# Loading x and the first weight slab in pieces on two queues, and starting the first product with two of its eight k

## What was changed

The first load of constants is the identity alone. SyncE's queue now has: the identity, x quarters 0, 1 and 2, the last quarter of slab 0 (k 6 and 7), x quarter 3, then slab 1 in two halves. ScalarE's queue has the gain and the other three quarters of slab 0. ScalarE and VectorE split slab 0 by quarters, in the order in which the products use them. TensorE transposes three quarters of x, does the 12 products of k 0 and 1, then transposes the last quarter of x and goes on with k 2 to 7. The idle products use a block of ones that VectorE writes, so three of them stand ahead of the wait for the identity; three more stand ahead of the first transposes, and one behind each of the first two quarters (before: two, then three behind every second quarter).

```diff
--- before.py
+++ after.py
@@ -478,15 +478,14 @@
 
         @block.sync
         def _(sp):
-            sp.dma_start(cst[:, 0:256], consts[:, 0:256]).then_inc(S("ident"), 16)
+            sp.dma_start(cst[:, 0:P], consts[:, 0:P]).then_inc(S("ident"), 16)
             xrows = A["x"][0].rearrange("(b p) c -> p b c", p=P)
             gate1 = A["ffn1_w_gate"][0].rearrange("(k p) c -> p k c", p=P)
-            for half in range(2):
-                for j in (2 * half, 2 * half + 1):
-                    c = slice(j * 256, (j + 1) * 256)
-                    sp.dma_start(xraw[:, :, c], xrows[:, :, c]).then_inc(S(f"x_in{j}"), 16)
-                sp.dma_start(raw[:, 0, half * 1024:(half + 1) * 1024].rearrange("p (k c) -> p k c", k=4),
-                             gate1[:, 4 * half:4 * half + 4, 0:256]).then_inc(S("raw0" if half else "raw_first"), 16)
+            for j in range(4):
+                c = slice(j * 256, (j + 1) * 256)
+                if j == 3:
+                    sp.dma_start(raw[:, 0, 1536:2048].rearrange("p (k c) -> p k c", k=2), gate1[:, 6:8, 0:256]).then_inc(S("raw0"), 16)
+                sp.dma_start(xraw[:, :, c], xrows[:, :, c]).then_inc(S(f"x_in{j}"), 16)
             win = A["w_in"][0].rearrange("(k p) c -> p k c", p=P)
             win2 = A["w_in_2"][0].rearrange("(k p) c -> p k c", p=P)
 
@@ -564,9 +563,11 @@
                 u = up_w.rearrange("(k p) c -> p k c", p=P)
                 s0 = SLAB0[up]
                 if s0 == 0:
-                    load(1, 0, u[:, :, 0:256])
+                    for half in range(2):
+                        sp.dma_start(raw[:, 1, half * 1024:(half + 1) * 1024].rearrange("p (k c) -> p k c", k=4),
+                                     u[:, 4 * half:4 * half + 4, 0:256]).then_inc(S("raw1" if half else "raw_second"), 16)
                     load(2, 0, g[:, :, 256:512])
-                    sp.dma_start(cst[:, 256:C_ALL], consts[:, 256:C_ALL]).then_inc(S("consts"), 16)
+                    sp.dma_start(cst[:, P:C_ALL], consts[:, P:C_ALL]).then_inc(S("consts"), 16)
                     tables = gains_and_biases() + small_tables()
                     for k in range(3, 10):
                         load(k, 0, (g, u)[k % 2][:, :, k // 2 * 256:(k // 2 + 1) * 256])
@@ -641,6 +642,24 @@
 
                 return lambda k: k % 2 == 0 and pe.wait_ge(*signal(st + "_lo", k // 2 + 1))
 
+            def quarter_in(j):
+
+                pe.wait_ge(*signal(f"x_in{j}", 16))
+                transpose_in(xraw, "x_ps", X_BANKS, (j,))
+
+            def first_slab(k):
+
+                if k == 0:
+                    pe.wait_ge(*signal("first_lo", 1))
+                if k == 2:
+                    quarter_in(3)
+                    lo_ready(pe, 0, 0, 0)
+                if k == 4:
+                    pe.wait_ge(*signal("fourth_lo", 1))
+                if k == 6:
+                    lo_ready(pe, 0, 0, 1)
+                normed_input("n1")(k)
+
             def norm_sums(st):
 
                 pe.wait_ge(*signal(st + "_ps", 3))
@@ -704,7 +723,8 @@
                 for half, (ka, kb) in enumerate(halves(nk)):
                     if part is not None and half != part:
                         continue
-                    lo_ready(pe, s, i, half)
+                    if before is not first_slab:
+                        lo_ready(pe, s, i, half)
                     for k in range(ka, kb):
                         if before is not None:
                             before(k)
@@ -735,7 +755,7 @@
 
                 s, n = SLAB0[name], ACC0[name]
                 open_acc(n)
-                product(s, 0, 8, n, xh, xl, before=normed_input(st))
+                product(s, 0, 8, n, xh, xl, before=first_slab if st == "n1" else normed_input(st))
                 if st == "n1":
                     product(s + 1, 0, 8, n + 1, xh, xl, before=lambda k: k == 4 and norm_spread(st))
                     return
@@ -841,14 +861,16 @@
                     ins.then_inc(S(st + "_pv"), 1)
                 return do_scores, do_transposes, do_outputs
 
+            def turning(n):
+
+                for _ in range(n):
+                    mm(Q[0][:, 0:P], stmp[:, 0, 0:P], stmp[:, 0, 0:P], start=True, stop=True, skip_group_check=True)
+
+            pe.wait_ge(*signal("warm", 1))
+            turning(3)
             pe.wait_ge(*signal("ident", 16))
             pe.wait_ge(*signal("g1_in", 16))
             nc.tensor.transpose(Q[4][:, 0:8], g1raw[0:8, :], cst[0:8, C_ID:C_ID + 8]).then_inc(S("g1_ps"), 1)
-
-            def turning(n):
-
-                for _ in range(n):
-                    mm(Q[0][:, 0:P], ident, ident, start=True, stop=True, skip_group_check=True)
 
             def transpose_in(src, st, banks, pieces=range(4)):
                 for j in pieces:
@@ -859,12 +881,11 @@
                             ins = nc.tensor.transpose(banks[j][:, o:o + P], src[:, b, k * P:(k + 1) * P], ident)
                     ins.then_inc(S(st), 1)
 
-            turning(2)
-            for j in range(4):
-                pe.wait_ge(*signal(f"x_in{j}", 16))
-                transpose_in(xraw, "x_ps", X_BANKS, (j,))
-                if j % 2:
-                    turning(3)
+            turning(3)
+            for j in range(3):
+                quarter_in(j)
+                if j < 2:
+                    turning(1)
 
             def gains_in(q, r):
 
@@ -1480,16 +1501,25 @@
                     ins.then_inc(S(st + "_pt"), 1)
                 return exps, transposed
 
-            def split_hi_first(half):
-
-                if half:
-                    loaded(act, 0)
-                nc.scalar.activation(wh[:, 0, half * 1024:(half + 1) * 1024], raw[:, 0, half * 1024:(half + 1) * 1024],
-                                     ACT.Copy).then_inc(S("w_hi"), 1)
+            gate1 = A["ffn1_w_gate"][0].rearrange("(k p) c -> p k c", p=P)
+
+            def first_load(ka, kb, sem):
+
+                act.dma_start(raw[:, 0, ka * 256:kb * 256].rearrange("p (k c) -> p k c", k=kb - ka),
+                              gate1[:, ka:kb, 0:256]).then_inc(S(sem), 16)
+
+            def first_split(ka, kb, sem):
+
+                A_(wh[:, 0, ka * 256:kb * 256], raw[:, 0, ka * 256:kb * 256], ACT.Copy).then_inc(S(sem), 1)
 
             act.dma_start(g1raw[:, :], A["ffn1_norm"][0].rearrange("(c p) -> c p", p=P)).then_inc(S("g1_in"), 16)
-            act.wait_ge(*signal("ident", 16))
-            A_(root[:, 2:4], ones[:, 0:2], ACT.Sqrt).then_inc(S("roots"), 1)
+            first_load(0, 2, "raw_first")
+            first_load(2, 4, "raw_third")
+            first_load(4, 6, "raw_fourth")
+            act.wait_ge(*signal("warm", 1))
+            A_(root[:, 2:4], stmp[:, 0, 0:2], ACT.Sqrt).then_inc(S("roots"), 1)
+            act.wait_ge(*signal("raw_first", 16))
+            first_split(0, 2, "first_hi")
             act.wait_ge(*signal("g1_ok", 1))
 
             def first_hi(j):
@@ -1500,13 +1530,18 @@
                 ins.then_inc(S("n1_hi"), 1)
 
             first_hi(0)
+            act.wait_ge(*signal("raw_third", 16))
+            first_split(2, 4, "w_hi")
             first_hi(1)
-            act.wait_ge(*signal("raw_first", 16))
-            split_hi_first(0)
             first_hi(2)
-            split_hi_first(1)
+            act.wait_ge(*signal("raw_fourth", 16))
+            first_split(4, 6, "fourth_hi")
+            loaded(act, 0)
+            first_split(6, 8, "w_hi")
             first_hi(3)
-            split_hi(act, 1)
+            act.wait_ge(*signal("raw_second", 16))
+            A_(wh[:, 1, 0:1024], raw[:, 1, 0:1024], ACT.Copy).then_inc(S("w_hi"), 1)
+            split_hi(act, 1, only=1)
             for b in range(TB):
                 if b:
                     act.wait_ge(*signal("x_sq", b))
@@ -2092,6 +2127,7 @@
                     yout(u, Q[4 + u % 2]).then_inc(S(st + "_yo"), 1)
                 return maxima, divide, leave
 
+            V.memset(stmp[:, 0, 0:P], 1.0).then_inc(S("warm"), 1)
             V.memset(vv[:, 2:3], EPS).then_inc(S("first_eps"), 1)
             dve.wait_ge(*signal("g1_ps", 1))
             V.tensor_copy(vec[:, 0:8], Q[4][:, 0:8]).then_inc(S("g1_ok"), 1)
@@ -2105,11 +2141,19 @@
                     ins = V.scalar_tensor_tensor(al[:, k, :], X_BANKS[j][:, c * T:(c + 1) * T], col(V_FFN1 + k), f(ah[:, k, :]), MUL, SUB)
                 ins.then_inc(S("n1_lo"), 1)
 
+            def first_rest(ka, kb, made, sem, count=1):
+
+                c = slice(ka * 256, kb * 256)
+                dve.wait_ge(*signal(made, count))
+                V.tensor_tensor(wl[:, 0, c], raw[:, 0, c], f(wh[:, 0, c]), SUB).then_inc(S(sem), 1)
+
+            first_rest(0, 2, "first_hi", "first_lo")
             first_low(0)
+            first_rest(2, 4, "w_hi", "w_lo")
             first_low(1)
-            split_lo(dve, 0, only=0)
             first_low(2)
-            split_lo(dve, 0, only=1)
+            first_rest(4, 6, "fourth_hi", "fourth_lo")
+            first_rest(6, 8, "w_hi", "w_lo", 2)
```

## The program it belongs to

```python
def rms_norm(x, g):
    xf = x.astype(jnp.float32)
    y = xf * lax.rsqrt(jnp.mean(xf * xf, axis=-1, keepdims=True) + NORM_EPS)
    return (y * g.astype(jnp.float32)).astype(x.dtype)

def swiglu(x, w_gate, w_up, w_down):
    return (jax.nn.silu(x @ w_gate) * (x @ w_up)) @ w_down

# first_block
h = rms_norm(x, ffn1_norm[l])
x = x + FFN_RESIDUAL_WEIGHT * swiglu(h, ffn1_w_gate[l], ffn1_w_up[l], ffn1_w_down[l])
...
# then sliding-window attention, mLSTM, a second feed-forward block, and the whole second block
```

## Baseline

| | value |
|---|---|
| time, median of 3 | 975.34 us (973.31 to 975.38) |
| profiled execution: its time | 973.32 us |
| profiled execution: its span | 971.6 us |
| TensorE matmul busy | 962.7 us, 99% of the span |
| VectorE busy | 686.2 us, 71% |
| ScalarE busy | 535.4 us, 55% |
| TensorE's share of the chain that ended last | 96% |

### Its profile

How to read it: one execution, slowest core, us unless ns; L and a number is a source line. 1 busy time by engine, 2 the same in 40 slices (tenths; PEclk the granted TensorE clock), 3 DMA queues, 4 the chain that set the end, 5 groups by cost and what they waited for, 6 DMA issues and landing times.

```text
span 971.6 us, 20503 instructions
## 1 busy us (share of the span) xinstructions
PE 962.7 (99%) x8302; PEld 947.3 (98%) x8302; DVE 686.2 (71%) x1060; ACT 535.4 (55%) x775; POOL 123.1 (13%) x81
## 2 busy tenths in 40 slices
PE   8999999999999999999999999999999999999998
PEld 8999999999999999999999999989999999999998
DVE  4767657477879968778676656596587588888752
ACT  6554454346558954455544555487565665445531
POOL 0111110000036000012111103300001022222100
PEclk9999999999999999999999999999999999999999
DMA  7765575555554535566655764444335355665762
GB/s 246 251 204 187 180 261 159 182 177 173 175 174 132 172 131 174 173 233 201 195 194 176 235 207 146 136 136 132 118 121 178 106 174 163 192 207 173 246 205 70
DMA packets 169086, 172.37 MB, mean 177 GB/s; under 512 B 5684, under 2 KB 166974, under 8 KB 168894
## 3 DMA queue, kind: packets, MB, share of 16 engines
q1 hardware_dynamic: 169006, 171.45, 54.1%
q10 hardware_dynamic: 16, 0.00, 0.0%
HBM read 170.39 MB, written 1.06 MB: 176 GB/s over the span
## 4 chain that ended last, share of the span: by engine, by line
PE 96%; DVE 2%; ACT 1%; DMA 1%; issue 0%; SPq 0%; DVEq 0%
PE acc L729 85%; PE part L775 1%; PE acc L775 1%; DVE wl L473 1%; PE part L815 1%; PE part L839 1%; DMA xraw<-in_x 1%; PE part L1123 1%; PE part L825 1%; PE part L1144 1%; DVE al L1919 0%; PE part L1323 0%; PE part L1113 0%; PE part L1304 0%; PE part L859 0%; PE part L938 0%
## 5 line engine op out<-in xcount | busy, mean ns | idle before, releaser
L454 ACT ACTIVATE wh<-raw 128x1024 fp32r<-128x1024 f32 (+2 forms) x292 | 317.6, 1112 | 270.2 <-PE acc L729 136.6
L473 DVE TENSOR_TENSOR wl<-raw,wh 128x1024 fp32r<-128x1024 f32 (+3 forms) x294 | 392.3, 1374 | 51.0 <-ACT wh L454 49.7
L729 PE MATMUL acc<-ah,wh 128*128 128x256 f32 x1520 | 424.3, 279 | 0.7 <-DVE xT L2057 0.3
L729 PE MATMUL acc<-al,wh 128*128 128x256 f32 x1520 | 420.4, 277 | 0.0
L729 PE MATMUL acc<-ah,wl 128*128 128x256 f32 x1520 | 420.4, 277 | 0.0
L729 PEld LDWEIGHTS acc<-ah,wh 128*128 128x128 f32 x1520 | 285.1, 188 | 4.7 <-issue 3.0
L729 PEld LDWEIGHTS acc<-ah,wl 128*128 128x128 f32 x1520 | 285.3, 188 | 0.0
L729 PEld LDWEIGHTS acc<-al,wh 128*128 128x128 f32 x1520 | 285.1, 188 | 0.1
L2775 POOL TENSOR_TENSOR sil<-sil,rstd 128x512 f32<-128x512 f32 x33 | 61.4, 1862 | 305.6 <-ACT sil L1441 214.3
L729 PE MATMUL acc<-hh,wh 128*128 128x256 f32 x352 | 97.3, 277 | 0.0
L729 PE MATMUL acc<-hh,wl 128*128 128x256 f32 x352 | 97.2, 276 | 0.0
(11 more groups left out here) (445 smaller groups left out, 1527.6 us busy)
## 6 DMA issues: line engine op xcount, KB each, us to landing
raw<-in_ffn_w_up SPq DMA_DIRECT2D x33, 1024.0 KB, 5.2
raw<-in_ffn_w_down SPq DMA_DIRECT2D x24, 1408.0 KB, 6.2
raw<-in_w_in SPq DMA_DIRECT2D x33, 1024.0 KB, 5.1
raw<-in_ffn_w_gate SPq DMA_DIRECT2D x32, 1024.0 KB, 5.2
raw<-in_w_out SPq DMA_DIRECT2D x8, 1024.0 KB, 4.8
raw<-in_w_proj_attn SPq DMA_DIRECT2D x4, 1024.0 KB, 4.8
raw<-in_w_proj_mlstm SPq DMA_DIRECT2D x4, 1024.0 KB, 4.9
raw<-in_xa_w_kv SPq DMA_DIRECT2D x4, 1024.0 KB, 4.7
```

The lines of the kernel that those rows point to most:

```text
L454: nc.scalar.activation(wh[:, slot, a * nw:b * nw], raw[:, slot, a * nw:b * nw], ACT.Copy).then_inc(S("w_hi"), 1)
L473: nc.vector.tensor_tensor(wl[:, slot, a * nw:b * nw], raw[:, slot, a * nw:b * nw], f(wh[:, slot, a * nw:b * nw]), SUB).then_inc(S("w_lo"), 1)
L729: ins = mm(dst, a, b, start=st and q == 0, stop=en_ and q == 2, skip_group_check=True)
```

## Forecast, written ahead of the run

It took the landing of x's last piece, short of transfer bandwidth, to set slab 0's end: 16.3 us before, 14.65 after, a gain of 1.65. 975.34 less 1.65 is 973.7; it forecast 973.6 us, range 971.5 to 975.4.

## Measured

Run time stayed within half a per cent, down by 0.27%.

| | before | after |
|---|---|---|
| time, median of 8 | 975.2 us (973.31 to 976.08) | 972.13 us (971.36 to 972.64) |
| ratio after to before | | 0.9973 (95% interval 0.9963 to 0.9982) |
| profiled execution: its time | 973.32 us | 972.47 us |
| profiled execution: its span | 971.6 us | 970.7 us |
| TensorE matmul busy in it | 962.7 us | 963.6 us |

The kernel became faster, by 3.07 us in the medians. The two profiled executions lie only 0.85 us apart: that of before is one of its shortest, that of after in the longer half of its eight. The traces of before and after therefore show only part of the gain.

The account below looks back on a forecast made before the run.

Parts of the forecast that it names:

- TensorE has next to no gaps, so an earlier slab 0 reaches the end nearly whole: TensorE, busy for 99% of the span once its dense products run, should pass slab 0's 1.65 us on nearly whole.
- The last quarter of x, at 8.54 us before and near 9.6 after, sets the end of slab 0: At the start, the landing of x's last piece sets slab 0's end: near 16.3 us before, 14.65 after.
- The sum for the extra bytes: Loads ahead of x's last quarter: 2.16 MB against 1.70; the extra 0.46 MB costs 1.2 to 1.5 us.
- Slab 1's rest had to come as much earlier as slab 0 ends: Slab 1's rest, made from 14.73 to 17.09 us before, must come 1.65 us earlier; this was expected to hold.
- 975.34 less the gain between two traced schedules: Whole kernel: 975.34 us less slab 0's gain of 1.65 is 973.7, with a spread as large as the gain.
- Slower if the new wait in the middle of slab 0 leaves the products at the early pace: Slab 0's 36 remaining products would take about 3.4 us more, giving 977.1 us; slower had a chance of 0.07.

## Afterwards

### Why the prediction was right in its direction and too small in its size

**The main cause.** The gain comes from the 12 products of k 0 and 1 that now stand ahead of the last quarter's transposes. They give TensorE work while the last quarter of x is still coming, so a late quarter no longer holds it up, and the waits behind which its clock fell are gone. In the trace of the changed kernel the last quarter lands at 10.3 us, TensorE comes to it at 11.01 and has not waited since 6.9 us, and none of its eight executions took over 972.64 us. The proof is the change with that one part undone, all four transposes of x ahead of the first product and loads, splits and idle products as changed: 974.38 us median, a ratio to before of 0.9996 (0.9983 to 1.0008). By the medians the early products are worth about 2.3 us, between kernels that were timed on different occasions; traced, 0.91 us of that is the order of the work itself and 1.34 us is time lost at the low pace. Seven of its eleven undisturbed executions lie above 974.2 us, and exactly these have a mean granted clock under 1.000. In none of the eight executions of the changed kernel, and in none of eleven with the old idle products (matmuls of a constant that only keep TensorE busy), is it under 1.000.

**What it removes.** Of 86 undisturbed executions of the kernel before, 44 took over 975 us and 27 under 974.2. In a traced long one (975.58 us) the last quarter of x landed at 10.24 us, TensorE idled 1.81 us ahead of the third quarter, its granted clock fell from 1.00 to 0.50 (2.4 to 1.2 GHz), and the first products ran 0.21 us apart instead of 0.12. Its products of slab 1 came 2.21 us later than in a short one of 973.63 us, 0.90 of that from x and 1.31 from the clock. But the fall accounts for a part of the long executions only. Where the mean granted clock of each execution is on record (78), 21 have 0.998, all of them between 974.35 and 975.83 us. Of the 39 over 975 us, 17 have 0.998 and 22 have 1.000, among them all eight over 976. None of these 22 was traced. A pace that doubles late would fit: without any idle products the kernel before took 975.35 us in a trace whose mean clock reads 1.000, with the products at the low pace until 14.9 us. A late landing of x would fit too.

**"TensorE has next to no gaps, so an earlier slab 0 reaches the end nearly whole": right.** Between the traces of before and after, the norm's spread (four small matmuls in the middle of slab 1) moved by 0.87 us and the last instruction by 0.85. Over ten traced runs with spreads at 18.5 to 21.4 us the time less that start stayed within 953.9 to 954.7 us (955.4 in an eleventh).

**"The last quarter of x, at 8.54 us before and near 9.6 after, sets the end of slab 0": wrong in both places.** Before, the quarter that landed at 8.54 us was the third; the last one landed at 9.3, and TensorE, still at the third one's transposes, did not wait for it. The sum for the extra bytes was good: 9.3 and 1.2 to 1.5, less 0.3, is 10.2 to 10.5, and the last quarter landed at 10.3. The rates were much the same with two queues: 341 GB/s against 316 from 5.6 to 8.1 us, 367 against 374 from 8.1 to 10.6. But the changed kernel does not wait for that quarter. TensorE comes to it only at 11.01 us, held by its own chain: the second quarter landed at 6.86, then two sets of transposes with idle products between them (2.4 us, mostly at the low pace) and the 12 products (1.70, where 1.4 was forecast). The last transposes took 0.44 us and not 0.8, since a part of the eight before had run at the low pace. By the same reading slab 0 then ends at 11.45 plus 36 products of 0.118, 15.7 us. It was forecast at 14.65. The end before was misread by two products: 48, not 46, stand behind 10.90, which is 16.55 and not 16.3. That leaves 0.85 us between the two traces, where 1.65 was forecast. Slab 1's rest had to come as much earlier as slab 0 ends, and that was right: it starts 1.43 us earlier, at 13.30 us and not at 14.73.

**"975.34 less the gain between two traced schedules": the step that failed.** The sum was worked out in the trace of an execution of 973.32 us, and taken off the median of 975.34. The 2 us between them were called spread, and no part of them was seen as removable. About half of the executions of before had them in whole or in part; in the traced long one they came from the pace and from the late quarter, and none of the changed kernel's executions shows them. The traced part (0.85) and this part (some 2.2) together make the 3.07 us of the medians. The forecast of 973.6 us was 1.5 us too high. That it was no further off is partly luck: the gain within one schedule was forecast twice too large and the gain in the spread at nothing, and the two errors offset each other in part. The result lay in the range of 971.5 to 975.4, and over 0.2% faster had been given a chance of 0.42, less than the 0.51 for no change.

**"Slower if the new wait in the middle of slab 0 leaves the products at the early pace": the mechanism is real, on the other side.** The kernel before had it, the changed kernel has next to none of it, as there is no wait in the middle of slab 0: only its first products run at the low pace, which costs 0.3 us. The rows that were cited for it, three idle products (six records) in 1.49 us and then in 0.83, were the sign that the start runs at either pace. The sum should have asked what the change does to that pace.

The Trainium skill, in "TensorE: Matmul & The Clock Gate", section "Part 1: The HAM clock gate (the "warmup" mystery)", says that the array runs at 1.2 or 2.4 GHz according to how busy it has been. The traces agree: every granted clock that was not in transition was 0.50 or 1.00, and it fell behind waits of 1.81 and of 1.72 us in two traces and in the second of two waits, of 1.18 and 0.94 us, in a third.

The Trainium skill, in "DMA: Bandwidth & Descriptors", section "Queues, rings and completion order", says that the queues of SyncE and ScalarE are rings on the same 16 DMA engines. The traces agree in so far as the second queue added next to nothing: with loads on both queues the rate from 8.1 to 10.6 us was 367 GB/s, with one queue 374.

**Other parts of the change.** The early idle products alone, put into the kernel before, gave 975.18 us, a ratio of 1.0003 (0.9989 to 1.0016): nothing. The changed kernel with the old idle products took 973.02 us (0.9986, 0.9973 to 0.9999) with no long execution, and its traced execution took the same 972.47 us. So the idle products are not the cause; whether they add a few tenths is open. The loads in pieces and on two queues were not tried by themselves. Together with the new idle products but without the early ones of slab 0 they gave 974.38 us, next to nothing against before. The early products with the old loads were not tried. What the new loads are needed for is seen in the traces only: the first product starts at 8.96 us, before all of slab 0 has come (its last piece, issued at 2.76, took 6.8 us to land).

**What stays open.** Four of the changed kernel's eight executions lie at 971.36 to 971.82 us and four at 972.45 to 972.64; the trace is of the second group, in which the pace doubled near 9.75 us, behind the first products. An earlier doubling in the first group would fit, but no trace shows it. Why the clock falls in some executions and not in others with nearly the same idle time (1.52 us without a fall at 973.69 us, 1.81 us with one at 975.58) is not settled either, nor what lengthens the 22 long executions of before with a mean clock of 1.000.

### What to carry to other kernels

Compare the time of the profiled execution with the median before building a sum on its trace; where they differ by more than the gain in question, the trace is of another kind of execution, and the difference may be what the change removes. At the start of a kernel, put real work of the tensor engine (here 12 products) where it would wait for the last piece of input: it hides the late piece, and the clock did not fall in any of 19 undisturbed executions built so. A fixed number of idle products is a poor filler, as the wait varies and so does their pace (12 of them where 3 had stood cut the long executions from 10 of 20 to 1 of 11, but moved the median only to 974.4 us; eight in each of two waits of the changed kernel's other order, where one and none had stood, gave 974.93 us). To see what untraced executions did, set their mean granted clock beside their times.

### What the runs showed of the hardware that was not expected

- The granted clock came up and went down again within the first 15 us: in one execution of the kernel before it was 1.00, fell to 0.50 near 11.0 us and was back near 14.4 us, which put 0.83 us on 72 products. Only some executions of the same program did this: 21 of 78 by their mean clock of 0.998.
- The granted clock in the profile reads 1.00 from the start of the span, although products ran at the low pace until about 9.75 us in the changed kernel, and until 14.9 us in the kernel before without idle products (0.21 us from start to start, 0.12 behind it). In the first microseconds the pace of the instructions is the better witness.
- The landing of the last quarter of x moved from 9.3 to 10.24 us between four traced executions of one and the same kernel.
